# Constant products in TensorE's pauses, and three reorderings, in a two-layer hybrid backbone

## The edit

Four things. `keep_busy` multiplies constants (identity by a constant tile, into a bank that is opened for the next real work and overwritten by it): before each norm's transposes, at two places of the first modulation products, before the first projection, before the routing sums and before the first expert product. The dense layer's output is gated early: GpSimd gates the sum of six chunks and adds it to H while the last chunk is computed, VectorE gates the last chunk's banks straight from PSUM (first group into `facc`, second into a temporary that it adds to H). The dt products run by channel pairs, each pair followed by its low parts; the column work for layer 1's modulation moves from before the scaling of tokens to behind it. VectorE's operations on rows gathered from other experts are spread over the down steps 1 to 4 of the last expert (`gather_gated` and `add_gathered` took both tiles at steps 3 and 4; they now take one tile each call).

```diff
@@ -635,13 +637,16 @@
             pool.wait_ge(h_ready, T)
             pool.memset(facc, 0.0).then_inc(facc_zero, 1)
 
-            for i, t in enumerate(range(0, T, 2)):
-                pool.wait_ge(facc_done, i + 1)
+            pool.wait_ge(facc_done, 1)
+            for t in range(T):
                 pool.tensor_tensor(facc[:, t, :], facc[:, t, :], modb[:, 3 if t < CT else 2, :], ALU.mult).then_inc(facc_gated, 1)
-                pool.wait_ge(facc_gated, i + 1)
-
-                pool.wait_ge(h_ready, T + t)
-                pool.tensor_tensor(H[:, t, :], H[:, t, :], facc[:, t, :], ALU.add).then_inc(h_ready, 1)
+                pool.wait_ge(facc_gated, t + 1)
+                pool.tensor_tensor(H[:, t, :], H[:, t, :], facc[:, t, :], ALU.add).then_inc(facc_added, 1)
+
+            for t in range(T):
+                pool.wait_ge(facc_done, t + 2)
+                pool.wait_ge(facc_added, T + t)
+                pool.tensor_tensor(H[:, t, :], H[:, t, :], facc[:, t, :], ALU.add).then_inc(facc_added, 1)
 
             pool.wait_ge(v_full, v0["norm2"] + 4)
             pool.wait_ge(a_full, a0["norm2"] + 4)
@@ -1430,18 +1435,38 @@
                     f = facc[:, t, hf * N:hf * N + N]
                     nc.vector.tensor_tensor(f, f, v_bank(g), ALU.add).then_inc(v_free, 1)
 
+            def sums_done():
+                dve.wait_ge(v_free, v0["ffn"] + NFV * (FC - 1))
+                dve.sem_inc(facc_done, 1)
+
             def last_down():
 
-                for t in range(T):
-                    add_down(1, (2 * t, 2 * t + 1), FC - 1)
-                    dve.wait_ge(v_free, v0["ffn"] + NFV * (FC - 1) + 4 + 2 * T + 2 * t + 2)
-                    if t % 2 == 0:
+                for j in range(2 * T):
+                    t, hf = j // 2, j % 2
+                    g = v0["ffn"] + NFV * (FC - 1) + 4 + j
+                    dve.wait_ge(facc_added, t + 1)
+                    dve.wait_ge(v_full, g + 1)
+                    nc.vector.tensor_tensor(facc[:, t, hf * N:hf * N + N], v_bank(g - NFV * (FC - 1)),
+                                            modb[:, 3 if t < CT else 2, hf * N:hf * N + N], ALU.mult).then_inc(v_free, 1)
+                    if hf:
+                        dve.wait_ge(v_free, g + 1)
                         dve.sem_inc(facc_done, 1)
-                    else:
-                        step(nc.vector.tensor_tensor(facc[:, t, :], facc[:, t, :], modb[:, 3 if t < CT else 2, :], ALU.mult))
-
-                        dve.wait_ge(h_ready, T + t)
-                        nc.vector.tensor_tensor(H[:, t, :], H[:, t, :], facc[:, t, :], ALU.add).then_inc(h_ready, 1)
+                for j in range(2 * T):
+                    t, hf = j // 2, j % 2
+                    g = v0["ffn"] + NFV * (FC - 1) + 4 + 2 * T + j
+                    c_ = slice(hf * N, hf * N + N)
+                    dve.wait_ge(v_full, g + 1)
+                    if j >= 4:
+                        dve.wait_ge(down_gated, j - 3)
+                    nc.vector.tensor_tensor(mod_unit[:, j % 4, :], v_bank(g - NFV * (FC - 1)),
+                                            modb[:, 3 if t < CT else 2, c_], ALU.mult).then_inc(v_free, 1)
+                    dve.wait_ge(facc_added, T + t + 1)
+                    dve.wait_ge(v_free, g + 1)
+                    ins = nc.vector.tensor_tensor(H[:, t, c_], H[:, t, c_], mod_unit[:, j % 4, :], ALU.add)
+                    ins.then_inc(h_ready if hf else down_gated, 1)
+                    if hf:
+                        dve.wait_ge(h_ready, T + t + 1)
+                        dve.sem_inc(down_gated, 1)
 
             def mod_sum(second, k0, i):
 
@@ -1468,6 +1493,8 @@
                 rest_weights(3, ip, p)
                 if more:
                     mod_sum(0, 0, i)
+                else:
+                    sums_done()
                 hidden(0, i)
                 rest_hidden(0, i)
                 if more:
@@ -1486,11 +1513,9 @@
                 rest_hidden(3, i)
                 if more:
                     rest_weights(6, ip, p)
-                add_down(0, range(T), i)
-                if more:
+                    add_down(0, range(T), i)
                     rest_weights(7, ip, p)
-                add_down(0, range(T, 2 * T), i)
-                if more:
+                    add_down(0, range(T, 2 * T), i)
                     add_down(1, range(2 * T), i)
                     rest_weights(8, ip, p)
 
@@ -1523,19 +1548,20 @@
                 norm_gain(1, 1)
                 dve.sem_inc(modc_ready, 1)
 
-            norm_dve(2, before_root=next_columns, after_tokens=lambda: rest_scan(0))
+            norm_dve(2, after_tokens=next_columns)
 
 
 
             g = v0["dt"]
-            dve.wait_ge(v_full, g + 1)
+            rest_scan(0)
+            for q in range(4):
+                dve.wait_ge(ahi_ready, 4 + q + 1)
+
+                dve.wait_ge(*((dt_used, q + 1) if q < 3 else (v_full, g + 1)))
+                nc.vector.tensor_tensor(a_lo[:, 2 * q:2 * q + 2, :], aT[:, 2 * q:2 * q + 2, :],
+                                        a_hi[:, 2 * q:2 * q + 2, :].bitcast(F32), ALU.subtract).then_inc(alo_ready, 1)
             nc.vector.tensor_tensor(dt_[:, :, :], v_bank(g)[:, 0:T * 2 * SH].rearrange("p (t h) -> p t h", t=T),
                                     dtb_b[:, :].unsqueeze(1).to_broadcast([P, T, 2 * SH]), ALU.add).then_inc(v_free, 1)
-
-            for q in range(4):
-                dve.wait_ge(ahi_ready, 4 + q + 1)
-                nc.vector.tensor_tensor(a_lo[:, 2 * q:2 * q + 2, :], aT[:, 2 * q:2 * q + 2, :],
-                                        a_hi[:, 2 * q:2 * q + 2, :].bitcast(F32), ALU.subtract).then_inc(alo_ready, 1)
             rest_scan(1)
             rest_scan(2)
             dve.wait_ge(v_free, g + 1)
@@ -1893,10 +1919,10 @@
                         dve.wait_ge(th_ready, cc + 1 + FC * j)
                         nc.vector.tensor_tensor(hT_lo[:, cc % 3, :, :], mv_bank(it).rearrange("p (k s) -> p k s", k=4),
                                                 hT_hi[:, cc % 3, :, :].bitcast(F32), ALU.subtract).then_inc(mv_free, 1)
-                    elif it == ("D", 3) and not more:
-                        gather_gated()
-                    elif it == ("D", 4) and not more:
-                        add_gathered()
+                    elif kind == "D" and cc in (1, 3) and not more:
+                        gather_gated(cc // 2)
+                    elif kind == "D" and cc in (2, 4) and not more:
+                        add_gathered(cc // 2 - 1)
                     elif kind == "X" and cc == 1 and more:
                         rest_tokens(j + 1)
                 if not more:
@@ -1976,6 +2002,7 @@
 
             def norm_pe(n):
                 tiles = NTILES[n]
+                keep_busy(open_v(v0[f"norm{n}"]), {1: 9, 2: 3, 3: 5}[n])
                 pe.wait_ge(xn_ready, sq_done[n] + len(tiles))
                 for i in range(4):
                     for odd in range(2):
@@ -2003,8 +2030,14 @@
                     last = nc.tensor.matmul(bank, al, bh, start=False, stop=(stop and i_ == len(pairs) - 1))
                 return last
 
+            def keep_busy(bank, n, c0=0):
+
+                for _ in range(n):
+                    nc.tensor.matmul(bank[:, c0:N], ident, const[:, c0:N], start=True, stop=True)
+
             pe.wait_ge(csil_ready, 1)
             pe.wait_ge(zeroed, 3)
+            keep_busy(open_v(v0["norm0"]), 4)
             for t in range(T):
                 pe.wait_ge(xn_ready, t + 1)
                 for k in range(KD):
@@ -2019,6 +2052,8 @@
             def first_products(part):
                 bank = open_v(v0["mod0"] + 2 * part)
                 for n, u in enumerate((part, part + 2)):
+                    if (part, n) == (0, 1):
+                        keep_busy(bank, 4, 2 * P)
                     pe.wait_ge(mod0_in[u], 16)
                     last = mod_products(bank[:, n * P:n * P + P], mod0_units[u])
                 last.then_inc(v_full, 1)
@@ -2065,6 +2100,7 @@
                         last.then_inc(w_used, 1)
 
             every = range(T)
+            keep_busy(open_a(a0["qkv"]), 6)
             project(0, 0, (0, 1))
             first_products(1)
             project(0, 0, (2, 3))
@@ -2210,9 +2246,12 @@
             pe.wait_ge(params_in, 16 * 9)
             g = v0["dt"]
             bank = open_v(g)
-            for t in range(T):
-                last = accumulate(bank[:, t * 2 * SH:(t + 1) * 2 * SH], [(aT[:, k, t * P:t * P + P], w_dt[:, k, :]) for k in range(KD)])
-            last.then_inc(v_full, 1)
+            for q in range(4):
+                for t in range(T):
+                    for k in (2 * q, 2 * q + 1):
+                        last = nc.tensor.matmul(bank[:, t * 2 * SH:(t + 1) * 2 * SH], aT[:, k, t * P:t * P + P], w_dt[:, k, :],
+                                                start=(k, t) == (0, 0), stop=k == KD - 1, skip_group_check=True)
+                last.then_inc(dt_used if q < 3 else v_full, 1)
 
```

(17 more changed lines are left out.)

## The computation

```python
h_lat = h_lat + g1_l * y_l                      # g1: gate of the token mixer
a_l = _modulate(_rms_norm(h_lat, norm2_g[i]), sh2_l, sc2_l)
# ... the same for h_ctx with the context's modulation, need_ctx only in layer 0
f = _swiglu(tokens, ...)   # layer 0: (silu(x @ w_gate) * (x @ w_up)) @ w_down
f = _moe(tokens, ...)      # layer 1: top 2 of 8 experts, each a SwiGLU
h_lat = h_lat + g2_l * f[:, f.shape[1] - n_lat:]
h_ctx = h_ctx + g2_c * f[:, :f.shape[1] - n_lat]
# layer 1's mixer starts with zxbcdt = a @ w_in; dt = softplus(dt + dt_bias)
```

## Baseline

| what | value |
|---|---|
| time, median of 3 | 2137.63 us (2136.73 to 2139.88) |
| profiled execution | 2136.72 us, span 2134.7 us |
| TensorE matmul busy | 2029.3 us, 95% |
| VectorE busy | 1568.1 us, 73% |
| ScalarE busy | 1104.0 us, 52% |
| GpSimd busy | 87.3 us, 4% |
| granted TensorE clock, mean | 0.978 of full speed |
| DMA | 501.95 MB, mean 235 GB/s |

### Profiler output for the unedited kernel

One profiled execution on the slowest core, in us unless ns is written; L12 is line 12 of the kernel. 1 busy time (PEld: TensorE's weight loads), 2 busy tenths in 40 slices (PEclk: granted clock), 3 DMA queues, 4 the chain that ended last, 5 costly groups with the idle time before them and its releaser, 6 DMA issues.

```text
span 2134.7 us, 27513 instructions
## 1 busy us (share of the span) xinstructions
PE 2029.3 (95%) x10098; PEld 1639.8 (77%) x10098; DVE 1568.1 (73%) x1515; ACT 1104.0 (52%) x1131; POOL 87.3 (4%) x69
## 2 busy tenths in 40 slices
PE   5999899999999899989888999999999999999997
PEld 4766678888888778857747888888888888888885
DVE  3675576666663586769637888888888879788898
ACT  4463422222222433422216777776877777777774
POOL 0001000000000100025200000000000000000100
PEclk9999999999999999999998999999999999999998
DMA  9362354344532122412045999999999999999994
GB/s 342 117 237 85 114 184 172 130 158 144 178 137 79 60 79 80 150 67 80 31 177 212 377 348 379 343 380 375 352 376 352 373 347 379 346 379 377 355 393 163
DMA packets 238186, 501.95 MB, mean 235 GB/s; under 512 B 10584, under 2 KB 51976, under 8 KB 238120
## 3 DMA queue, kind: packets, MB, share of 16 engines
q1 hardware_dynamic: 231976, 490.46, 63.7%
q0 software_dynamic: 1904, 5.89, 0.7%
q10 hardware_dynamic: 4240, 4.70, 0.6%
HBM read 494.71 MB, written 6.31 MB: 235 GB/s over the span
## 4 chain that ended last, share of the span: by engine, by line
PE 61%; issue 25%; DVE 9%; ACT 2%; DMA 1%; POOL 1%; SPq 0%; ACTq 0%; DVEq 0%; POOLq 0%
PE PS L2419 13%; PE PS L2423 13%; PE PS L2422 13%; PE PS L2001 4%; PE PS L2003 4%; PE PS L2002 4%; PE PS L1941 3%; PE PS L2367 3%; DVE m_lo L1719 2%; PE PS L2095 1%; PE PS L2462 1%; DMA w_raw<-in_attn_w_qkv 1%; PE PS L2304 1%; PE PS L2345 1%; PE PS L1954 1%
## 5 line engine op out<-in xcount | busy, mean ns | idle before, releaser
L1719 DVE TENSOR_TENSOR m_lo<-m_raw,m_hi 128x2048 fp32r<-128x2048 f32 x336 | 752.1, 2287 | 141.7 <-ACT m_hi L1054 140.9
L1054 ACT ACTIVATE m_hi<-m_raw 128x2048 fp32r<-128x2048 f32 x336 | 622.5, 1908 | 70.6 <-DMA m_raw<-in_moe_w_gate 41.8
L2419 PE MATMUL PS<-m_hi,xe_hi 128*128 128x512 f32 x896 | 351.6, 392 | 9.9 <-DVE m_lo L1719 5.8
L2422 PE MATMUL PS<-m_lo,xe_hi 128*128 128x512 f32 x896 | 349.7, 390 | 0.0
L2423 PE MATMUL PS<-m_hi,xe_lo 128*128 128x512 f32 x896 | 349.7, 390 | 0.0
L2419 PEld LDWEIGHTS PS<-m_hi,xe_hi 128*128 128x128 f32 x896 | 168.7, 188 | 48.2 <-DVE m_lo L1719 9.4
L2423 PEld LDWEIGHTS PS<-m_hi,xe_lo 128*128 128x128 f32 x896 | 168.8, 188 | 35.4
L2422 PEld LDWEIGHTS PS<-m_lo,xe_hi 128*128 128x128 f32 x896 | 168.8, 188 | 34.5
L2419 PE MATMUL PS<-m_hi,hT_hi 128*128 128x512 f32 x448 | 180.2, 402 | 2.9 <-DVE hT_lo L1894 2.9
L2001 PE MATMUL PS<-a_hi,f_hi 128*128 128x512 f32 x448 | 175.4, 391 | 2.0 <-DVE a_lo L1403 2.0
L2423 PE MATMUL PS<-m_hi,hT_lo 128*128 128x512 f32 x448 | 175.5, 392 | 0.0
(11 more groups left out here) (342 smaller groups left out, 3155.5 us busy)
## 6 DMA issues: line engine op xcount, KB each, us to landing
m_raw<-in_moe_w_gate SPq DMA_DIRECT2D x112, 1024.0 KB, 5.3
m_raw<-in_moe_w_up SPq DMA_DIRECT2D x112, 1024.0 KB, 5.7
m_raw<-in_moe_w_down SPq DMA_DIRECT2D x112, 1024.0 KB, 5.3
slab<-in_w_mod SPq DMA_DIRECT2D x19, 2048.0 KB, 9.8
s_raw<-in_ssd_w_in SPq DMA_DIRECT2D x20, 1024.0 KB, 5.2
f_raw<-in_ffn_w_gate SPq DMA_DIRECT2D x14, 1024.0 KB, 4.9
f_raw<-in_ffn_w_up SPq DMA_DIRECT2D x14, 1024.0 KB, 5.1
f_raw<-in_ffn_w_down SPq DMA_DIRECT2D x14, 1024.0 KB, 4.9
```

Source lines behind the costliest of these rows:

```text
L1054: nc.scalar.activation(m_hi[:, v % HS_, :], m_raw[:, v % RS, :], ACT.Copy).then_inc(moe_hi, 1)
L1719: nc.vector.tensor_tensor(m_lo[:, v % RS, :], m_raw[:, v % RS, :], m_hi[:, v % HS_, :].bitcast(F32), ALU.subtract)\
L2419: ins = nc.tensor.matmul(bank, hi, w_hi, start=start, stop=False)
L2422: nc.tensor.matmul(bank, hi, w_lo, start=False, stop=False)
```

## Forecast, written ahead of the run

The prediction took TensorE, busy for 95% of the span, as the bound; 10 (dense layer's end) + 1.5 (norm) + 4 (experts) + 1 (start) + 3.5 (tail) = 20 us less, hence 2118 us, range 2110 to 2128.

## Timing with the edit

The edit hardly moved the run time (-0.42%).

The changed kernel took 2129.14 us (median of six; 2124.52 to 2130.91) against 2137.41 us: ratio 0.9958, 95% interval 0.9945 to 0.9971. That is 8.3 us less by the medians and some 9 by the ratio, clear of the noise and less than half of the 20 us forecast, outside the range given. The profiled execution took 2130.22 us, span 2128.2 us.

The account below looks back on a forecast made before the run.

Parts of the forecast that it names:

- Dense layer's end: Gap from the dense layer's last down products to the first projection: earlier stream, low parts, transposes, column work; 10 us won.
- Forming low parts by channel pairs: Behind the step-size products: rests of the activations formed by channel pairs, so the first projection starts sooner; 1.7 us saved.
- the earlier stream: Dense layer's end: gating each bank straight from PSUM makes the stream H complete some 6 to 7 us earlier.
- 1 to 2: Dense layer's end: the 32 transposes ahead, at half clock before, give 1 to 2 us.
- less 0.9: Dense layer's end: the column work put behind the scaling takes 0.9 us back.
- 7.34 us for the step-size products: Dense layer's end: the time the step-size products take in the profile of the kernel before, 7.34 us.
- Clock at the experts: From the norm before the experts to their first product: constant products bridge the pauses and keep the clock; 4 us won.
- the strongest way to be slower: Half-clock constants outlast pauses and delay real work, GpSimd's sixteen additions slow VectorE's in the dense layer; near 2143 us; slower 0.03.
- Clock at the start and at the norm ahead of the dense layer: Constant products bridging pauses: 1 us at the start, where the weight wait hides the rest, 1.5 us at the norm.
- Tail: Last expert: moving half of VectorE's four gathered-row operations away cuts TensorE's 2.91 us wait and slow matmuls; 3.5 us.

## Review

### Why the prediction was wrong

The main cause is where and at which clock TensorE did its extra and its narrow work. Two things took back what the change wins elsewhere, some 10 us by the ratios and 12 by the medians. With the constant products ahead of the routing sums and of the first expert product taken out, the kernel took 2123.05 us in place of 2129.14: these two groups stand behind the waits that they were to fill. With one more constant product of 0.88 us ahead of the step-size products besides, it took 2117.54 us (ratio 0.9912 in place of 0.9958): without it the clock falls to half as those products run, and they take 12.15 us in place of 7.33. That last kernel stands where I had put the changed one.

**Dense layer's end, forecast 10 us: right up to the step-size products, wrong behind them.** From the modulation columns to the first step-size product the kernel before took 20.4 us (719.02 to 739.45), the changed one 13.7 (715.59 to 729.27): 6.8 us won by gating from PSUM, the moved column work and fast transposes. Forming low parts by channel pairs, forecast at 1.7 us, is worth 2.5: with the old order put back alone the kernel took 2131.94 us. (The 10 us were also summed too high: 6 to 7 for the earlier stream, 1.7 and 1 to 2, less 0.9, give 7.8 to 9.8.) The step that failed is the term that I took over unchanged from the profile of before, 7.34 us for the step-size products. They began at full clock, ran at half from about 2 us on and took 12.15, and eight or nine slow projection products (0.43 us apart for 0.23) followed, 1.7 us. From the columns to the chunk sums 3.0 us were left of the 10.

**Clock at the experts, forecast 4 us won: wrong in sign.** Constants were to bridge the pauses there, of which I had named the one of 4.05 us (one of 2.81 stands ahead of the routing sums), and I had not asked behind which wait they are issued. They stand behind the wait for the routing mask and the wait for the tables of the experts' tokens, began only when these were over and ran mostly at half clock, 0.7 to 0.9 us a pass for 0.44: 3.6 us ahead of the routing sums and 5.8 ahead of the first expert product, of which only half a microsecond lay in a pause. From the router's products to the first expert product it took 27.9 us for 21.4 before, 6.5 lost, and full-speed products behind gave some 2 us back. The danger was in my prediction as the strongest way to be slower (constants at half clock in front of the real work). It came true at two of the eight places; its other half, GpSimd's operations slowing the dense layer (twelve in the program, eight of them additions, where I wrote sixteen), did not: that layer became 2.5 us shorter, and 0.5 us shorter in the kernel without constants.

**Clock at the start and at the norm ahead of the dense layer, forecast 1 and 1.5 us: right at the norm, not seen at the start, and more comes from elsewhere.** From the last product of attention to the first dense product it took 14.3 us for 15.9 (232.90 to 247.21, 232.22 to 248.14): the 1.5 us are there. But that last product of attention came 0.7 us later, so nothing is seen of what was forecast at the start; the scatter there is as large. In the profiled pair the first dense product came 0.9 us earlier; over the six kernels with constants it came at 244.9 to 247.2 us, over the two without at 248.1 and 248.7. The dense layer itself is 1.5 to 2.8 us shorter in every kernel that has constants. The view of waits from 256 to 700 us shows one difference, TensorE's wait for a down addition of VectorE. This line (total, times, longest, us) is the changed kernel's, the next that of the changed kernel without constants; in the kernel before the wait was 1.9 us:

```profile
PE PS L2028 <- DVE slab L1436: 0.2, 1, 0.2
```

```profile
PE PS L2028 <- DVE slab L1436: 2.1, 1, 2.1
```

Where constants stand ahead of the norm and its transposes run at full clock, the wait is all but gone; no run isolates the link. I had not counted it.

**Tail, forecast 3.5 us: right.** With the operations on gathered rows dealt out, TensorE no longer waits ahead of the last down products (2.91 us before) and they keep the full clock. Without any constants, from the first expert product to the end it took 992.3 us against 996.4: 4.1 us.

In sum the profiled pair gives 0.9 + 2.5 + 3.0 + 0.6 - 6.5 + 6.0 = 6.5 us (2134.7 to 2128.2), the medians' ratio 9. What I had as 20 us is there, for the most part, once both losses are taken out: the ratio is then 0.9912, 19 us. In the profile of that kernel, the fastest of its four executions, the parts are near the forecast ones as well: 9.5 us at the dense layer's end for 10, some 3 us at the experts for 4; another 2.4 us, in the dense layer itself, had not been counted. The constants as the change places them are worth nothing: put alone on the kernel before they gave 2136.85 us, and without them the reorderings alone gave 2127.18 us.

### What to carry to other kernels

Filler work must be issued ahead of the wait whose time it fills; behind the wait it is delay. Here twelve passes of it, mostly at the slow clock, made the way to the first expert product 6.5 us longer. Ahead of the transposes of the norm in front of the dense layer nine constant products did fill the pause, 7.9 of its 8.6 us; no run moved the two misplaced groups ahead of their waits. A trace tells at once: the idle time must stand behind the filler and not in front of it. And when a stage is brought forward, price its products at the clock that they will meet there and not at the one in the old trace: look at what TensorE does in the microseconds ahead, and where a stretch of narrow products loses the clock behind a pause, try one wide product in the pause: here it was worth 6.5 us of that stage.

### What the runs showed of the hardware

A TensorE that is busy throughout can still be slowed. In the changed kernel 64 narrow products of 64 columns took 12.15 us with no idle time among them; they began at a granted clock of 1.00, after 3.71 us of transposes at full clock and a pause of 1.33 us, and some 2 us later it was 0.50 (1.2 GHz) for the rest. The same 64 products kept 1.00 where the clock had come up during the transposes just before them, or where one constant product of 512 columns stood ahead of them (7.33 us each time). What separates the first case from the changed kernel's is open.

How the clock falls differs between executions: of six of the changed kernel one took 2124.52 us at a mean clock of 0.987, the others 2127.85 to 2130.91 at 0.983 to 0.985. A mean clock higher by 0.003 is a share of 0.006 of the span, 13 us, moved from half to full clock, about as long as the slow stretch around the step-size products; that it is this stretch is argued from the means, not seen in a trace. The Trainium skill, "TensorE: Matmul & The Clock Gate", section "What's actually happening", says that the count of slow matmuls of one and the same kernel varies from run to run with the phase at which it starts; this scatter is in keeping with it.

The clock came up under transposes alone. In the changed kernel without constants nothing but transposes ran from 727.75 us until 733, the mean clock was 0.59 from 728 to 732 and 1.00 from 732 on, and the next real product came at 734.30. The Trainium skill, "TensorE: Matmul & The Clock Gate", section "Part 4: PE-mode transpose", says that the full clock does not engage for transposes, as they do not count as busy in the same way; on this kernel's fp32 transposes the measurement says otherwise, and it decides.
